# One resident buffer for all experts' gate-up biases, rows picked by a one-hot stationary

## The edit

All biases come in by one load of 256 KB into one buffer of 128 partitions, laid out on the host's side as gate rows (two for each expert) in partitions 0 to 63 and linear rows in 64 to 127. For each expert VectorE makes a 128x128 stationary that has ones only on that expert's rows, as a product of two constants; the bias matmul takes it in place of the constant one. The three small buffers, their zeroing and the two loads an expert fall away.

```diff
-        BIAS = [roped[:, 1024:1536], rot_a[:, :], att[:, 0:512]]
+        BIAS = roped[:, 1024:1536]
+        PICK = rot_a[:, 0:P]
...
-            def bias_load(r, e):
-                for g in range(2):
-                    sp.dma_start(BIAS[r][SLOTS * g:SLOTS * g + 2, :],
-                                 bgu_v[e, g, :, :].rearrange("e n c -> (e n) c")).then_inc(bias_in[r], 16)
...
-                if n == LOADS:
-                    sp.wait_ge(zeroed, 3)
-                    bias_load(0, slice(0, 1))
...
-                if isinstance(i, int) and i < PERIOD:
-                    sp.wait_ge(zeroed, i + 3)
-                else:
-                    sp.wait_ge(bias_used, i - 2)
-                bias_load(r, e)
...
             wait_sb(pool, f"yb1{T - 1}")
-            nc.gpsimd.memset(BIAS[0], 0.0).then_inc(zeroed, 1)
...
+            pool.dma_start(BIAS, b_gate_up).then_inc(bias_in, 16)
+            pool.wait_ge(zeroed, 2)
...
-            def bias(m, r):
-
-                pe.wait_ge(bias_in[r], m * 32 + 32)
+            def bias(i):
+
+                pe.wait_ge(pick_ready, i + 1)
                 for g, b in enumerate((BG, BL)):
                     half = slice(SLOTS * g, SLOTS * (g + 1))
-                    ins = nc.tensor.matmul(b[:, :], const("half_of")[half, :], BIAS[r][half, :], start=True, stop=False)
+                    ins = nc.tensor.matmul(b[:, :], PICK[half, :], BIAS[half, :], start=True, stop=False)
                 ins.then_inc(bias_used, 1)
...
+            def pick(i, e):
+
+                if not (isinstance(i, int) and i == 0):
+                    dve.wait_ge(bias_used, i)
+                one_expert = cst[:, bass.ds(e + CONST["expert_of"][0], 1)]
+                nc.vector.tensor_scalar(PICK, const("row_of"), one_expert, None, ALU.mult).then_inc(pick_ready, 1)
...
+            pick(0, 0)
             with dve.Fori(0, N_EXPERTS - 1) as i:
                 dve.wait_ge(xg_ps, i + 1)
                 one_hot(i + 1, p_ready)
+                pick(i + 1, i + 1)
                 swiglu(i)
...
-    c["half_of"] = (q % SLOTS == np.arange(P)[None] // SLOTS) * 1.0
+    c["row_of"] = (q % 2 == np.arange(P)[None] // SLOTS) * 1.0
+    c["expert_of"] = (q % SLOTS // 2 == np.arange(N_EXPERTS)[None]) * 1.0
```

More of the change, by code:

```diff
@@ L57 @@
                   ("chunk_mask", 3 * P), ("before", P), ("ones", P), ("slot_no", SLOTS),
-                  ("extra_base", EXTRA_COLS), ("extra_no", EXTRA_COLS), ("half_of", P)):
+                  ("extra_base", EXTRA_COLS), ("extra_no", EXTRA_COLS), ("row_of", P), ("expert_of", N_EXPERTS)):
     CONST[_name] = (_at, _w)
@@ L86, in hybrid_block_kernel @@
     dn_v = w_down.rearrange("a e (h p k) n -> (a e) h p k n", h=2, k=4)
-    bgu_v = b_gate_up.rearrange("a e (g n c) -> (a e) g n c", g=2, c=COLS)
     bdn_v = b_down.rearrange("a e n -> (a e) n")
@@ L294, in hybrid_block_kernel @@
         b_down_in = sem("b_down_in")
-        bias_in = [sem(f"bias_in{r}") for r in range(3)]
+        bias_in = sem("bias_in")
+        pick_ready = sem("pick_ready")
         squares = sem("squares")
@@ L511, in _ @@
             wait_sb(pool, f"yb1{T - 1}")
-            nc.gpsimd.memset(BIAS[0], 0.0).then_inc(zeroed, 1)
             nc.gpsimd.memset(PG[:, :, :, :], 0.0).then_inc(zeroed, 1)
             nc.gpsimd.memset(Y_0, 0.0).then_inc(zeroed, 1)
-            pool.wait_ge(zeroed, 3)
+            pool.dma_start(BIAS, b_gate_up).then_inc(bias_in, 16)
+            pool.wait_ge(zeroed, 2)
             for h in range(2):
@@ L519, in _ @@
             pool.wait_ge(merged, 2 * T)
-            nc.gpsimd.memset(BIAS[1], 0.0).then_inc(zeroed, 1)
-            wait_sb(pool, "logits")
-            nc.gpsimd.memset(BIAS[2], 0.0).then_inc(zeroed, 1)
             pool.wait_ge(b_down_in, 32)
@@ L987, in item @@
                 if extra:
-                    bias(m, r)
+                    bias(i)
                 def landed(j):
@@ L1012, in item @@
                     pe.wait_ge(h_read, i + 1)
-                    bias(m + (r + 1) // PERIOD, (r + 1) % PERIOD)
+                    bias(i + 1)
                 pe.wait_ge(pg_ready, i + 1)
@@ L1034, in item @@
                     ins.then_inc(load_used[GU_LOADS] if h == 0 else y_ps, 1)
-            bias(0, 0)
+            pe.wait_ge(bias_in, 16)
+            bias(0)
             for r in range(PERIOD):
@@ L1381, in extra_gated, with extra_pick @@
                 ins.then_inc(pg_ready, 1)
+            def pick(i, e):
[3 more added lines that the diff above has]
+                nc.vector.tensor_scalar(PICK, const("row_of"), one_expert, None, ALU.mult).then_inc(pick_ready, 1)
+            def extra_pick(q):
+                e = dve.value_load(table_i[0:1, bass.ds(q, 1)], min_val=0, max_val=N_EXPERTS - 1)
+                pick(q + N_EXPERTS, e)
             def gates_in_sbuf(i):
@@ L1408, in prepare @@
             def prepare():
+                extra_pick(0)
                 extra_route(0)
@@ L1415, in extra @@
                 i = q + N_EXPERTS
+                extra_pick(q + 1)
                 extra_route(q + 1)
@@ L1476 @@
     arrays, args = {}, []
+    bias = _np.asarray(inputs["b_gate_up"]).reshape(N_EXPERTS, 2, 2, COLS)
+    inputs["b_gate_up"] = bias.transpose(1, 0, 2, 3).reshape(P, COLS)
     for name in _INS:
```

## The program it belongs to

```python
h = xb @ w_gate_up[e] + b_gate_up[e]          # (1024) -> 2 * 1024
gate = jnp.minimum(h[:, :D_EXPERT], SWIGLU_LIMIT)
lin = jnp.clip(h[:, D_EXPERT:], -SWIGLU_LIMIT, SWIGLU_LIMIT)
glu = gate * jax.nn.sigmoid(SWIGLU_ALPHA * gate)
return ((lin + 1.0) * glu) @ w_down[e] + b_down[e]
```

## The kernel as it stood

| what | value |
|---|---|
| median time | 1293.2 us |
| the profiled execution's own time, its span | 1291.46 us, 1289.6 us |
| TensorE busy | 1222.6 us (95%) |
| VectorE, ScalarE, GpSimd busy | 244.7, 218.6, 4.4 us |
| bytes read from HBM | 451.44 MB, mean 351 GB/s |
| chain that ended last | PE 67%, DMA 27% (bias loads 10% + 8% + 8%), SyncE's queue 4% |
| one expert on TensorE at 412.69 us, to the same point of the next | 26.94 us |
| last gate-up matmuls, expert 31 | end 1264.62 us |
| after a 2.25 us wait at 887.71 us, against an expert without a dip of the clock | L927 0.69 for 0.44 us, L1021 1.06 for 0.65, L947 1.06 for 0.72, first eight L1031 2.43 for 1.88 |

### Profiler output for the unedited kernel

How to read it: one execution, slowest core, us unless ns; L and a number is a source line. 1 busy time by engine, 2 the same in 40 slices (tenths; PEclk the granted TensorE clock), 3 DMA queues, 4 the chain that set the end, 5 groups by cost and what they waited for, 6 DMA issues and landing times.

```text
span 1289.6 us, 13140 instructions
## 1 busy us (share of the span) xinstructions
PE 1222.6 (95%) x5186; PEld 511.5 (40%) x5186; DVE 244.7 (19%) x622; ACT 218.6 (17%) x380; POOL 4.4 (0%) x13
## 2 busy tenths in 40 slices
PE   6999999999999999999999999999999999999996
PEld 4764565544533333333333333333333333333332
DVE  0237333211131111111111111111111111111112
ACT  2230232200221111111111111111111111111101
POOL 0000000000000000000000000000000000000000
PEclk9999999999989999999999999999999999999999
DMA  9753314443779999999999999999999999999993
GB/s 320 267 196 130 131 66 163 140 158 136 301 303 418 429 428 431 428 431 427 432 427 430 431 430 430 430 430 430 429 428 431 429 431 428 431 428 431 429 429 148
DMA packets 64971, 452.89 MB, mean 351 GB/s; under 512 B 8848, under 2 KB 16400, under 8 KB 34992
## 3 DMA queue, kind: packets, MB, share of 16 engines
q1 hardware_dynamic: 62112, 448.32, 83.9%
q10 hardware_dynamic: 2768, 4.06, 0.9%
q0 software_dynamic: 64, 0.13, 0.0%
HBM read 451.44 MB, written 1.05 MB: 351 GB/s over the span
## 4 chain that ended last, share of the span: by engine, by line
PE 67%; DMA 27%; SPq 4%; DVE 1%; issue 1%; ACT 0%; ACTq 0%; DVEq 0%
PE bank L1002 21%; PE bank L746 16%; PE bank L1031 12%; DMA rot_a<-in_b_gate_up 10%; DMA att<-in_b_gate_up 8%; DMA roped<-in_b_gate_up 8%; PE bank L734 7%; PE bank L964 2%; SPq L452 2%; PE bank L936 2%; PE bank L955 2%; PE bank L728 1%; PE bank L947 1%; SPq L447 1%; DMA ring<-in_w_in 1%; PE bank L1021 1%
## 5 line engine op out<-in xcount | busy, mean ns | idle before, releaser
L1002 PE MATMUL bank<-ring,att 128*64 128x512 f32 x1376 | 302.8, 592 | 0.0
L1002 PEld LDWEIGHTS bank<-ring,att 128*64 128x64 f32 x1376 | 98.6, 137 | 197.1 <-issue 194.5
L1031 PE MATMUL bank<-ring,roped 128*64 128x512 f32 x688 | 154.7, 597 | 1.0 <-ACT roped L694 1.0
L746 PE MATMUL bank<-ring,hT_m 128*128 128x512 f32 (+2 forms) x384 | 149.6, 544 | 3.7 <-DMA ring<-in_w_in 3.7
L1391 DVE TENSOR_SCALAR att<-bank 128x512 f32<-128x512 f32 x32 | 22.1, 691 | 661.5 <-PE bank L1002 661.5
L746 PEld LDWEIGHTS bank<-ring,hT_m 128*128 128x128 f32 x384 | 72.1, 192 | 67.0 <-issue 57.4
L690 ACT ACTIVATE roped<-att 128x512 f32<-128x512 f32 x32 | 20.2, 630 | 404.9 <-DVE att L1391 404.9
L1031 PEld LDWEIGHTS bank<-ring,roped 128*64 128x64 f32 x688 | 47.8, 138 | 90.8 <-issue 87.6
L1002 PE MATMUL bank<-mem_kv,att 128*64 128x512 f32 x336 | 75.7, 592 | 0.0
L955 PE MATMUL bank<-rot_b,mem_qr 64*128 64x512 f32 x264 | 66.3, 615 | 2.5 <-issue 1.8
L936 PE MATMUL bank<-mem_v,mem_qr 128*64 128x512 f32 x256 | 62.2, 607 | 0.1
(11 more groups left out here) (194 smaller groups left out, 937.0 us busy)
## 6 DMA issues: line engine op xcount, KB each, us to landing
ring<-in_w_gate_up SPq DMA_DIRECT2D x86, 2048.0 KB, 32.6
ring<-in_w_down SPq DMA_DIRECT2D x43, 2048.0 KB, 35.8
mem_kv<-in_w_gate_up SPq DMA_DIRECT2D x21, 2048.0 KB, 35.0
ring<-in_w_in SPq DMA_DIRECT2D x10, 2048.0 KB, 7.9
mem_q<-in_w_down SPq DMA_DIRECT2D x11, 1024.0 KB, 32.1
mem_qn<-in_w_down SPq DMA_DIRECT2D x11, 1024.0 KB, 35.9
hT_m<-in_w_gate_up SPq DMA_DIRECT2D x11, 1024.0 KB, 28.6
mem_k<-in_w_gate_up SPq DMA_DIRECT2D x11, 1024.0 KB, 32.0
```

The source lines that it names most:

```text
L746: last = nc.tensor.matmul(o[:, 0:width], a[:, k, tok(t)], w[:, k, :], start=(k == 0), stop=(k == KD - 1))
L1002: ins = nc.tensor.matmul((BG, BL)[n // 2][SLOTS * (n % 2):SLOTS * (n % 2 + 1), :], lhs, w[k][:, n * COLS:(n + 1) * COLS], start=False, sto ...
L1031: ins = nc.tensor.matmul(BY[SLOTS * n:SLOTS * (n + 1), :], ACT_T[:, k, SLOTS * h:SLOTS * (h + 1)], w[k // 2][:, a:a + COLS], start=(h == 0 ...
```

## Measured

Change in run time: +0.52%.

The kernel after takes 1300.96 us (median of five runs, 1300.57 to 1302.45) against 1295.03 us (1291.22 to 1295.98) for the kernel before: ratio 1.0052, 95% interval 1.0041 to 1.0063. It is slower by 0.5%. The bytes read are the same to 0.02 MB, TensorE's busy time too (1221.8 us against 1222.6), and VectorE works 6.6 us more.

A forecast was written before the change was run, and what follows sets the result against it. The prediction took the DMA engines to bound the kernel from about 370 us to the end of the weight stream. It summed 1293.2 - 4.6 (bias rows gone) + 4.5 (late first pick) to 1293.1 and predicted 1293.0 us, range 1288.0 to 1298.0.

The forecast's parts named there:

- the waits for bias loads, a quarter of the chain, are not worth a quarter: Expert loop: bias loads only ride in the weights' queue; without them TensorE waits later, at the fourth gate-up load.
- the small rows cost the stream 0.16 us an expert: Weight stream: bias loads land 29.43 us apart per expert, where 430 GB/s would give 29.28.
- 4.6 us come back without them: End of the kernel: without the bias rows, earlier last weights and a shorter tail give -4.6 us.
- a lag of 4 us: End of the weight stream: one or two DMA engines carrying the 2 KB bias rows finish 4 us late.
- 0.8 us in the tail: Tail: about 0.8 us gained because TensorE no longer meets expert 31 late.
- with the rows gone the last weights come that much earlier: End of the weight stream: removing the bias rows removes the lag of 4 us from the last weights.
- the late first pick costs 4.5 us, wait and clock: First expert: pick behind VectorE's routing delays TensorE and DMA 3.0 us, a clock dip about 1.5; together +4.5 us.
- The strongest way to the slower side: Whole kernel: lag not from bias rows, only 0.8 us returns against 4.5, giving 1296.9 us; slower overall had chance 0.24.
- a longer dip of the clock: First expert, within the slower case: TensorE's clock stays low longer after idling, giving 1298.5 us.

## Review

### Why the prediction was wrong

The prediction was 1293.0 us, no change; the kernel took 1300.96 us, 0.5% slower. The main cause is two costs of about 6 us each, of which the sum had one, too small, and the other not at all. One is the first pick, made too late: in the kernel before, nothing but holding the first bias matmul back to the same moment cost 7.1 us, and in the kernel after, making the first pick early took the ratio from 1.0052 to 1.0011. The other is 32 more columns of constants, which shift three of the nine weight places by 128 bytes, so that all nine lie 128 bytes past a multiple of 256: in the kernel before, 32 unused columns at that place cost 6.0 us. Against them stand 4.8 us gained: with the pick early and the constants at their old width the kernel took 1289.08 us against 1293.86. The single differences do not add up exactly (7.1 + 6.0 - 4.8 is 8.3, measured 5.9).

- *That the waits for bias loads, a quarter of the chain, are not worth a quarter.* Right. The stream of weights bounds an expert (29.43 us before, 29.47 after, while TensorE needs 26.9). TensorE's wait at the bias, 2.0 to 2.4 us for most experts, became waits of 0.81 and 1.24 us at the third and fourth gate-up load.
- *That the small rows cost the stream 0.16 us an expert and that 4.6 us come back without them.* The cost is right: with the old small loads put back beside a first pick made early, an expert took 29.62 us instead of 29.47, and the kernel 2.9 us more. With the first pick early and the constants at their old width the gain came too, 4.8 us. (The two parts of this term, a lag of 4 us and 0.8 us in the tail, add to 4.8 and not 4.6, and 12.58 MB at 430 GB/s are 29.26 us and not 29.28; neither matters here.) In the kernel after, the step "with the rows gone the last weights come that much earlier" failed. It took the rest of the stream as unchanged, and the sum held no term for the wider constants. They were in the diff: 128 columns went, 160 came. The rate fell from 430 to 427 GB/s over the whole stream, 0.19 us an expert (29.47 against 29.28 with the old width), which ate the saving.
- *That the late first pick costs 4.5 us, wait and clock.* The mechanism is right and the size was too small. The wait was 3.29 us (predicted 3.0). The clock cost 2.4 us instead of 1.5: after the wait TensorE ran at a granted clock of 0.52, its lower level, the two bias matmuls took 2.08 us instead of 1.13, and the first load's matmuls 5.11 instead of 3.65. With matmuls that filled the wait, the granted clock stayed at 1.00 and these took 3.65 us again. The Trainium skill's page "TensorE: Matmul & The Clock Gate", section "Part 1: The HAM clock gate", says that "the default state is throttled, and activity releases the throttle"; the traces agree, 0.52 after 3.29 idle microseconds and 1.00 with the filler. What the end pays is 5.3 us (0.41%) in the kernel after and 7.1 in the kernel before, which their intervals do not tell apart, since the first matmuls free the place of the next load and DMA stands idle until then.
- *The strongest way to the slower side.* This way supposed that the lag was not the rows' doing. It had the sign by luck: it gave up the gain from the rows, which was there, and left the addresses out as well. With a longer dip of the clock it came to 1298.5 us, still 2.5 below the measured time.

Why the 128 bytes cost is shown in part. The nine weight places are the six buffers of the ring and three spare ones that serve the attention before; the constants lie between them. With everything behind the constants shifted by 256 bytes instead, the kernel lost nothing (1.0000), so it is alignment. Shifting only the part with the three spare weight places cost all of it (1.0048), so it is not the operand buffers behind that part. The durations of the DMA packets between 700 and 1200 us say where the time goes. With all nine places at multiples of 256 bytes every 8 KB packet took 309 ns and every 16 KB packet 611 ns. In the kernel after, with all nine 128 past, they took 313.6 and 614.8 ns on average. In the kernel before, with only the six ring places 128 past, they took 309.1 and 612.1 ns, and 78% of the 16 KB packets still 611. So the last three misaligned places cost most of the loss, and they also slow the packets into the ring: 81% of the 16 KB packets took over 611 ns, and only one in seven goes to a shifted place.

The Trainium skill's page "DMA: Bandwidth & Descriptors", section "How a descriptor splits into AXI transactions", has a descriptor cut at multiples of 256 bytes, so that one that starts elsewhere costs additional beats; it says this of what a transaction reads, and here it is the address written to that moved. An estimate from that page is 260 beats instead of 256 for 8 KB and 516 instead of 512 for 16 KB, which is 4.8 ns on either packet at the 309 ns that 8 KB took. With all nine places 128 past, the packets grew by 4.6 and 3.8 ns, near that. With the six ring places 128 past, the 16 KB packets grew by 1.1 ns on average, and 78% of them not at all. So a fixed price for each misaligned packet does not carry it: it holds about right when every place is misaligned, and a third of the places aligned hides most of it. It fits that aligning the ring and the constants too brought the kernel only 0.05% (ratio 0.9995, 0.9986 to 1.0004). What couples the packets in this way stays open. That it is the loads' writes and not the neighbours in the shifted part (the residual, the normed input that TensorE gathers from, the routing weights) was not isolated; what speaks for the writes is that aligning the ring (and the constants with it), with those neighbours at multiples of 256 bytes before and after, took the share of slow 16 KB packets from 22% to none.

### What to carry to other kernels

Where a stream of loads bounds the kernel, ask of every change when its first transfer is released and what now stands ahead of that. A new operand for the first iteration belongs where its engine is idle, not where the loop begins. And treat the width of a small resident table as part of the change: compare the addresses of the large DMA buffers before and after, and the GB/s of a steady stretch, before crediting or blaming the instructions. A share of DMA in the chain of waits says whose landing was seen, not what its removal is worth.

### What the runs showed of the hardware

- Three of nine destinations of the weight loads moved from a multiple of 256 bytes to 128 past one, where the other six already lay: 430 to 427 GB/s and 0.5% of the kernel's time, three times over (ratios 1.0049 and 1.0048, and 1.0011 against 0.9958).
- DMA packets into nine aligned places all took 309 ns (8 KB) and 611 ns (16 KB). With six of nine places 128 bytes past a multiple of 256 the means were 309.1 and 612.1 ns and the kernel's time the same within 0.1%; with all nine, 313.6 and 614.8 ns.
- Two loads of 4 KB an expert, 0.07% of the bytes, lengthened an expert by 0.5% (29.62 us for 29.47), while the mean rate of all engines stayed at 427 GB/s. Each of their 2 KB packets took 84 ns.
- After 3.29 us of idle TensorE the granted clock was 0.52, and the next matmuls took 2.4 us more, at a point where the wait and the slow matmuls both passed to the end.
